# Four groups of the FFN down projection by seven half products, placed between the up products

## The diff under test

- The down product of two rows and eight chunks is computed by seven half products too (dP1 to dP7): the 2 rows against two halves of four chunks, and the tokens as two interleaved halves. Each has 2 column pieces of 268 columns in layer 0 (260 in layer 1) and 4 chunks: 8 matmuls, 56 in all.
- These seven stand between the up products of the cycle instead of behind P7, and start one cycle later (LAG).
- ScalarE copies three partial sums of each pair of rows out of PSUM (`snap_d`), VectorE adds four results into the row buffers (`staged`), and GpSimd adds the three copies to them (`row_sums`).
- VectorE makes four sums of weight quarters for each pair (`down_sums`), and for each group of chunks sums of the activations (`act_sums`).
- The sums of the up weights are made in the cycle that uses them, in one set of buffers, where they were made one cycle ahead in two. The up rows, too, are kept in three buffers in place of four.
- Seven weight buffers in place of six; the down weights are loaded between the two up tiles of their cycle; GpSimd's descriptor memory is set to 4096 bytes.

The core of the diff:

```diff
-NWB = 6
+NWB = 7
...
+LAG = 2
...
-    n = j - FST[1] - 1
+    n = j - FST[1] - LAG
...
-                out += [("w_up", l * 2 * FC + j, 1, 0, KC), ("w_up", l * 2 * FC + FC + j, 1, 0, KC)]
+                out += [("w_up", l * 2 * FC + j, 1, 0, KC)]
                 if down_pair(j) is not None:
                     g, m = down_pair(j)
                     out += [("w_down", l * KC + m, 2, FST[g], FGS[g])]
+                out += [("w_up", l * 2 * FC + FC + j, 1, 0, KC)]
...
-    nc = bass.Bass("TRN2", target_bir_lowering=False)
+    nc = bass.Bass("TRN2", target_bir_lowering=False, dynamic_dma_scratch_size=4096)
...
-        wsum = lambda j, i: Hb(WSUM_O + (3 * (j % 2) + i) * 512, 1024)
+        wsum = lambda i: Hb(WS_O + i * 512, 1024)
...
+        def d_x(l, q, k0, nk, side):
+            lo = fb(l, 0)[0]
+            return CT[l][:, FST[q] % 16 + k0:FST[q] % 16 + k0 + nk, lo:W].rearrange("p k (c s w) -> p k c s w", c=2, s=2)[:, :, :, side, :]
+
+        def d_sum(l, i):
+            n = 8 * wd(l)
+            t = {1: rstd_t[:, 0:n // 2].bitcast(BF16), 2: Hb(T2_O, n), 4: Hb(T4_O, n)}[i]
+            return t.rearrange("p (k c w) -> p k c w", k=4, c=2)
+
+        d_snap = lambda l, i: Uf(DSN_O + (i - 1) * (ROW // 2), 2 * wd(l)).rearrange("p (c w) -> p c w", c=2)
+        d_wsum = lambda i: Ub(DS2_O, 512) if i == 2 else Hb(DS1_O if i == 1 else DS4_O, 512)
...
                 for cur, prev, _ in cycles():
+                    part = down(l, cur, wdn, turn) if cur is not None and down_pair(cur) is not None else {}
                     if cur is not None:
                         P1(cur)
                     else:
@@ -767,29 +799,79 @@
                         filler()
                     if prev is not None:
                         P3(prev)
+                    if part:
+                        part["dP1"]()
                     if cur is not None:
                         P6(cur)
+                    if part:
+                        part["dP2"]()
+                        part["dP6"]()
                     if prev is not None:
                         P4(prev)
+                    if part:
+                        part["dP7"]()
+                        part["dP5"]()
                     if cur is not None:
                         P2(cur)
+                    if part:
+                        part["dP4"]()
+                        part["dP3"]()
+                    if cur is not None:
                         P5(cur)
                         P7(cur)
-                        if down_pair(cur) is not None:
-                            z = (0, 4, 6)[turn[0] % 3]
-                            down(l, cur, (2, 3, z, z + 1, 2, 3))
-
-            def down(l, j, where):
-                i = next(number)
-                for (q, m, b), at in zip(tiles_of(j), where):
-                    lo, hi = fb(l, b)
-                    key = (l, "down", q, m, b)
-                    old = banks.take_at(key, at)
-                    p.wait_ge(*banks.free(old, signals))
-                    w = weights(i)
+
+            def down(l, j, wdn, turn):
+                q, m = down_pair(j)
+                n, at = wd(l), {}
+
+                def w(k):
+                    return wb_t[:, wdn[j] % NWB, 512 * k:512 * k + 512]
+
+                def product(name, out, lhs, rhs, first):
+                    for c in range(2):
+                        for k in range(4):
+                            ins = e.matmul(out[:, c, 0:n], lhsT=lhs[:, 128 * k:128 * k + 128], rhs=rhs[:, k, c, :], start=first and k == 0, stop=k == 3, skip_group_check=not first)
+                    ins.then_inc(*filled.up(l, name, j))
+
+                def dP1():
+                    weights(wdn[j])
                     p.wait_ge(*v_act.at(l, FST[q] + FGS[q] - 1))
-                    chain(ps_t[:, at, 0:hi - lo], range(FGS[q]), lambda k: w[:, m % 2, k, :], lambda k: CT[l][:, (FST[q] + k) % 16, lo:hi], True, key)
-                filled.note("w", i)
+                    at["D"] = pair_of_banks((l, "D", j), 2)
+                    product("dP1", at["D"], w(0), d_x(l, q, 0, 4, 0), True)
+
+                def dP2():
+                    at["Y"] = pair_of_banks((l, "Y", j), (0, 4, 6)[turn[0] % 3])
+                    product("dP2", at["Y"], w(1), d_x(l, q, 4, 4, 0), True)
+
+                def dP6():
+                    p.wait_ge(*a_quad.at(l, "d1", j))
+                    p.wait_ge(*v_dsum.at(l, j, 2))
+                    p.wait_ge(*v_dt.at(l, q, 2))
+                    product("dP6", at["D"], d_wsum(2), d_sum(l, 2), False)
+
+                def dP7():
+                    at["Z"] = pair_of_banks((l, "Z", j), (0, 4, 6)[turn[0] % 3])
+                    p.wait_ge(*v_dsum.at(l, j, 3))
+                    p.wait_ge(*v_dt.at(l, q, 3, 3))
+                    product("dP7", at["Z"], w(2), d_x(l, q, 0, 4, 1), True)
+
+                def dP5():
+                    p.wait_ge(*a_quad.at(l, "d2", j))
+                    p.wait_ge(*v_dt.at(l, q, 1))
+                    product("dP5", at["D"], d_wsum(1), d_sum(l, 1), False)
+
+                def dP4():
+                    p.wait_ge(*v_down.at(l, "22", j))
+                    p.wait_ge(*v_dt.at(l, q, 4))
+                    product("dP4", at["Z"], w(3), d_sum(l, 4), False)
+                    filled.note("w", wdn[j])
+
+                def dP3():
+                    p.wait_ge(*a_quad.at(l, "d3", j))
+                    p.wait_ge(*v_dsum.at(l, j, 4))
+                    product("dP3", at["D"], d_wsum(4), d_x(l, q, 4, 4, 1), False)
+
+                return {"dP1": dP1, "dP2": dP2, "dP6": dP6, "dP7": dP7, "dP5": dP5, "dP4": dP4, "dP3": dP3}
...
+            def snap_d(l, i, j):
+                a.wait_ge(*filled.at(l, {1: "dP1", 2: "dP6", 3: "dP5"}[i], j))
+                if down_pair(j - 1) is not None:
+                    a.wait_ge(*g_row.at(l, i, j - 1))
+                copied_quad(l, f"d{i}", j, d_snap(l, i), ps_t[:, 2:4, 0:wd(l)])
...
-            def staged(l, q, m, b):
-                lo, hi = fb(l, b)
-                key = (l, "down", q, m, b)
-                part = stg(slot_of[q, m], ROW)[:, lo - fb(l, 0)[0]:hi - fb(l, 0)[0]]
-                v.wait_ge(*filled.at(*key))
-                v.wait_ge(*s_in[slot_of[q, m]].at(l, q, m))
-                e.tensor_tensor(out=part, in0=bank_of(key)[:, 0:hi - lo], in1=part, op=ALU.add).then_inc(*v_down.up(*key))
-                banks.freed(key, v_down)
+            def staged(l, name, j):
+                (q, m), n = down_pair(j), wd(l)
+                r = slot_of[q, m + (name in ("21", "22"))]
+                part = d_row(l, r, name in ("12", "22"))
+                key = (l, {"11": "Y", "12": "D", "21": "Z", "22": "Z"}[name], j)
+                i = banks.of((*key, 0))
+                v.wait_ge(*filled.at(l, {"11": "dP2", "22": "dP7", "21": "dP4", "12": "dP3"}[name], j))
+                v.wait_ge(*s_in[r].at(l, q, m + (name in ("21", "22"))))
+                e.tensor_tensor(out=part, in0=ps_t[:, i:i + 2, 0:n], in1=part, op=ALU.add).then_inc(*v_down.up(l, name, j))
+                if name != "22":
+                    for c in range(2):
+                        banks.freed((*key, c), v_down)
+
+            def down_sums(l, j, only):
+                i = DOWN_TILE[l, j]
+                wf = wb_t[:, i % NWB, :]
+                a11, a12, a21, a22 = (wf[:, 512 * k:512 * k + 512] for k in range(4))
+                v.wait_ge(*s_w[i % NWB].at(i))
+                for n, before, out, x, y, op in ((1, "dP5", d_wsum(1), a21, a22, ALU.add), (2, "dP6", d_wsum(2), d_wsum(1), a11, ALU.subtract),
+                                                 (3, None, a21, a11, a21, ALU.subtract), (4, "dP3", d_wsum(4), a12, d_wsum(2), ALU.subtract)):
+                    if n not in only:
+                        continue
+                    if before and down_pair(j - 1) is not None:
+                        v.wait_ge(*filled.at(l, before, j - 1))
+                    if n > 1:
+                        v.wait_ge(*v_dsum.at(l, j, 2 if n == 4 else 1))
+                    e.tensor_tensor(out=out, in0=x, in1=y, op=op).then_inc(*v_dsum.up(l, j, n))
+
+            def act_sums(l, q, n, i=None):
+                j = FST[q] + FGS[q] + LAG
+                if n == 3:
+                    v.wait_ge(*v_act.at(l, FST[q] + 4 + i))
+                    if q == 0:
+                        v.wait_ge(*v_act.at(l, PLAIN - 1, 2))
+                    out, x, y, op = d_x(l, q, i, 1, 1)[:, 0], d_x(l, q, 4 + i, 1, 1)[:, 0], d_x(l, q, i, 1, 1)[:, 0], ALU.subtract
+                    e.tensor_tensor(out=out, in0=x, in1=y, op=op).then_inc(*v_dt.up(l, q, 3, i))
+                    return
+                if q:
+                    v.wait_ge(*filled.at(l, {1: "dP5", 2: "dP6", 4: "dP4"}[n], j - 1))
+                v.wait_ge(*(v_dt.at(l, q, 3, 3) if n == 2 else v_dt.at(l, q, 2)))
+                out, x, y, op = {2: (d_sum(l, 2), d_x(l, q, 0, 4, 1), d_x(l, q, 0, 4, 0), ALU.add),
```

(142 more changed lines are left out.)

24 lines of the change are left out of this document (12 added, 12 removed).

## What the kernel has to compute

```python
hn = rmsnorm(h, norm_ffn)
up = hn @ w_up                                   # 2048 -> 2 * 5632
upc, new_ffn = causal_dwconv(st_ffn, up, ffn_conv)   # width 3
h = h + (jax.nn.silu(upc[..., :D_FF]) * upc[..., D_FF:]) @ w_down   # 5632 -> 2048
```

## Where the time went without the edit

| | |
|---|---|
| Time, median of 2 runs | 2952.16 us (2952.02 to 2952.29) |
| Profiled execution | 2952.01 us, span of the slowest core 2950.4 us |
| Granted TensorE clock, mean of each core | 0.992 to 0.994 |
| TensorE busy | 2871.4 us (97%), 22,059 matmuls |
| VectorE busy | 1898.9 us (64%) |
| ScalarE busy | 963.8 us (33%) |
| GpSimd busy | 524.1 us (18%) |
| VectorE in the slices of layer 0 with down products (about 700 to 1300 us) | 6 to 7 tenths |
| TensorE on the chain that ended last | 90% of the span |

### One profiled run, no edit

How to read it: one execution, slowest core, us unless ns; L and a number is a source line. 1 busy time by engine, 2 the same in 40 slices (tenths; PEclk the granted TensorE clock), 3 DMA queues, 4 the chain that set the end, 5 groups by cost and what they waited for, 6 DMA issues and landing times.

```text
span 2950.4 us, 58949 instructions; the slowest of 8 cores (2941.4 to 2950.4 us)
## 1 busy us (share of the span) xinstructions
PE 2871.4 (97%) x22059; PEld 2069.0 (70%) x22059; DVE 1898.9 (64%) x3097; ACT 963.8 (33%) x1528; POOL 524.1 (18%) x751
## 2 busy tenths in 40 slices
PE   7899998999999999999999999999999999999997
PEld 4566665877777777766666666668787777777664
DVE  3475529777777676764545853478777777777456
ACT  4133122332232222345541412224232223223465
POOL 0130142000000000024322302400000000001531
PEclk9999999999999999999999999999999999999998
DMA  8634687468778778685356357755777887776833
GB/s 193 152 77 75 108 160 143 71 165 198 184 187 203 178 193 191 161 176 112 58 112 130 63 90 124 147 121 107 182 191 191 199 190 185 195 194 137 180 63 130
DMA packets 180871, 436.33 MB, mean 148 GB/s; under 512 B 41328, under 2 KB 76912, under 8 KB 180592
## 3 DMA queue, kind: packets, MB, share of 16 engines
q0 software_dynamic: 70016, 213.48, 42.2%
q1 hardware_dynamic: 105552, 212.10, 23.4%
q10 hardware_dynamic: 5024, 6.98, 0.9%
HBM read 535.62 MB, written 102.48 MB: 216 GB/s over the span
## 4 chain that ended last, share of the span: by engine, by line
PE 90%; DVE 3%; DMA 3%; ACT 1%; issue 1%; SPq 1%; DVEq 0%; POOL 0%; ACTq 0%; POOLq 0%
PE ps L478 47%; PE ps L710 35%; PE ps L673 6%; PE ps L579 1%; DMA wb<-w_up 1%; DMA h<-xT 1%; SPq L1820 1%; DVE xa L1393 0%; DVE h L1586 0%; DMA U<-hc 0%; DVE xb L1393 0%; DMA wb<-w_in 0%; DMA wb<-w_out 0%; ACT L911 0%; DVE U L1305 0%
## 5 line engine op out<-in xcount | busy, mean ns | idle before, releaser
L478 PE MATMUL ps<-xa,wb 128*128 128x364 bf16 (+7 forms) x4800 | 742.5, 314 | 27.8 <-DMA wb<-w_in 15.7
L478 PE MATMUL ps<-xb,wb 128*128 128x364 bf16 (+5 forms) x4800 | 737.1, 313 | 6.5 <-DMA wb<-w_up 3.5
L478 PEld LDWEIGHTS ps<-xa,wb 128*128 128x128 bf16 x4800 | 467.6, 98 | 283.9 <-issue 36.8
L478 PEld LDWEIGHTS ps<-xb,wb 128*128 128x128 bf16 x4800 | 468.2, 98 | 258.0 <-issue 10.9
L1494 DVE SCALAR_TENSOR_TENSOR h<-h,cstt 128x1056 f32<-128x1056 f32 (+1 forms) x328 | 426.0, 1299 | 66.7 <-ACT h L1082 49.1
L1045 ACT ACTIVATE h<-ps 128x540 f32<-128x540 f32 (+1 forms) x328 | 201.2, 614 | 769.1 <-PE ps L710 769.0
L1697 POOL DMA_DIRECT2D wb<-w_up x176 | 95.3, 541 | 1382.8 <-PE ps L710 1281.3
L710 PE MATMUL ps<-U,h 128*128 128x270 bf16 (+1 forms) x2624 | 332.0, 278 | 5.3 <-DVE xa L1541 4.2
L710 PEld LDWEIGHTS ps<-U,h 128*128 128x128 bf16 x2624 | 257.0, 98 | 53.4 <-issue 6.0
L1082 ACT ACTIVATE h<-h,cstt 128x1072 f32<-128x1072 f32 (+1 forms) x164 | 192.8, 1176 | 291.8 <-DVE h L1472 284.1
L1472 DVE TENSOR_TENSOR h<-ps,h 128x540 f32<-128x540 f32 (+1 forms) x164 | 116.2, 709 | 221.8 <-PE ps L710 206.1
(11 more groups left out here) (166 smaller groups left out, 2690.5 us busy)
## 6 DMA issues: line engine op xcount, KB each, us to landing
wb<-w_up POOLq DMA_DIRECT2D x176, 512.0 KB, 7.2
wb<-w_in POOLq DMA_DIRECT2D x68, 512.0 KB, 6.7
h<-hspill SPq DMA_DIRECT2D x64, 536.0 KB, 5.6
hspill<-h SPq DMA_DIRECT2D x64, 536.0 KB, 3.8
h<-hspill SPq DMA_DIRECT2D x64, 520.0 KB, 5.8
hspill<-h SPq DMA_DIRECT2D x64, 520.0 KB, 3.9
wb<-w_down POOLq DMA_DIRECT2D x64, 512.0 KB, 8.4
wb<-w_out POOLq DMA_DIRECT2D x32, 512.0 KB, 9.4
```

Of the source, the lines that this page charges most:

```text
L478: ins = e.matmul(out, lhsT=lhs(k), rhs=rhs(k), start=first and k == ks[0], stop=key is not None and k == ks[-1])
```

## Forecast, written ahead of the run

TensorE was taken to bound the kernel where the change acts; it sheds 32 x 0.83 + 32 x 0.81 = 52 us, against 8 us of new TensorE waits. Predicted 2908 us, range 2897 to 2932 us.

## Measured

Run time went up by 5.5%.

The kernel got slower: 3112 to 3115 us, against 2952.1 us before in the same comparison, a ratio of 1.055 (95% interval 1.0536 to 1.0563). The profiled execution took 3113.18 us, with a span of 3111.6 us on its slowest core.

A forecast was written before the change was run, and what follows sets the result against it.

The forecast's parts named there:

- TensorE sheds 52 us of matmul time: Down products in both layers: 56 shorter matmuls replace 48, saving 0.83 or 0.81 us each, 32 per layer, 52 us in all.
- VectorE goes from about 75% to near 88% and fits, with 8 us of new TensorE waits: VectorE's cycle: 2.2 us more work while the cycle shrinks from 20.2 to 19.4 us; 8 us of waits estimated over two layers.
- ScalarE's copies and GpSimd's sums "fit in their idle time": The new copies on ScalarE and sums on GpSimd were claimed to fit in those engines' idle time; no cost was given.
- The way to the other side: Weight loads held by descriptor memory or GpSimd's sums, or VectorE's order delaying TensorE: about 3004 us, slower by under 2%.
- The price of 96 us: The other side's cost from VectorE's order: TensorE waiting some 1.5 us in each of 64 cycles, added to 2908 us.

## Review

### Why the prediction was wrong

The change computes the down projection of four channel groups by seven half products between the up products. It was forecast at 2908 us (2897 to 2932), a gain of 1.5%; it took 3112 us, 5.5% more than the 2952 us before.

**The main cause.** It is where the three adds into the residual rows, which the change gives to GpSimd in every cycle, stand in GpSimd's order. Behind the load of the down weights, which waits for P7, the last up product of a cycle, they run for 3.89 us just when VectorE makes the first sum of up weights for the next cycle. That sum takes up to 4.92 us instead of 0.68. The change makes these sums in the cycle that uses them, and TensorE waits for them before the up product P6, 60 times in 64 cycles and 122.5 us in all; whether sums made a cycle ahead would have absorbed the hold is not shown. With nothing changed but these adds issued before that load, as soon as VectorE's third result is in its row buffer, the kernel took 2905.7 us; with them moved to VectorE, 2900.5 us. That is the whole difference of 207 to 212 us from the 3112 measured, and both times lie in the forecast range.

**TensorE sheds 52 us of matmul time: right.** Two products of eight matmuls of 268 columns start 0.91 us apart, 114 ns a matmul, where 115 was forecast. With the adds early TensorE was busy for 2819.4 us, 52.0 less than the 2871.4 before. With the adds on VectorE the kernel is 1.8% faster than before (2900.5 us against 2954.2 in the same comparison), 54 us.

**VectorE goes from about 75% to near 88% and fits, with 8 us of new TensorE waits: right in size once the adds are out of the way.** With the adds early VectorE is busy 84% of the stretch from 700 to 1250 us (465 of 550 us; before 72%), and TensorE was idle for 85.1 us, 6 more than the 79.0 before. In the kernel as measured VectorE did not keep ahead, but not for its load: with its new sums cut to a few columns and the adds where the change has them it still took 3077 us.

**ScalarE's copies and GpSimd's sums "fit in their idle time", at no cost: for GpSimd's sums, the step that failed.** GpSimd had the time (25% busy over the span). What was not asked is what its adds do to others while they run and when they finish. Two things, each of which was measured apart:

- They hold up VectorE's sums of two bfloat16 operands from SBUF. With the rows completed early by adds of one column and three adds of full width on other data at the old place, the kernel took 3044 us, 138 above the one with early adds, though these three took 3.16 us in place of 3.89. The Trainium skill, page SBUF — State Buffer, section "SBUF: two separate sides", says that VectorE and GpSimd share one pair of ports, that an operation of VectorE in a two-port mode, or one with two inputs in SBUF against an operation of GpSimd that reads SBUF, and the one of GpSimd exclude each other, and that whichever starts first keeps the pair for its whole instruction. The traces agree with the exclusion (4.92 us against 0.68). A VectorE add with one input in PSUM took 0.72 us beside the adds, as it does without them. In length the runs differ from the page, and they decide: the sum waited for all three adds, though its record begins 0.47 us before theirs.
- They hold the rows. With the adds cut to one column at the same place, so that no weight sum was held (0.68 us), the kernel still took 3032 to 3043 us, since VectorE waited 168 us for rows that were stored and fetched late. The two costs do not add up in the kernel as measured: while the held sum makes the cycle long, the rows arrive nearly in time (7.5 us of such waits).

**The clock, not in the forecast.** The spans of the kernel as measured and of the one with early adds are 3111.6 and 2904.5 us. Of the 207 us between them TensorE's idle time makes 144 (228.8 against 85.1) and its busy time 63 (2882.8 against 2819.4), with the same matmuls. In 30 of the 60 cycles with a wait of about 2 us before the up product P6, the granted clock went to half, 1.2 GHz, for about 3 us. With waits of at most 1.5 us there (the three adds of 3.16 us) no P6 ran slow, and the busy time was 2839.9; so some 43 of the 63 us go with the clock, an estimate from these two busy times. What decides between the cycles with and without the drop is not shown.

**The way to the other side** named GpSimd's sums, but as a delay of the weight loads, and VectorE's order with waits of 1.5 us a cycle, 3004 us in all. TensorE has no new wait for weights. It did wait for VectorE's weight sums, 2.1 us in most cycles, but because GpSimd held them up. TensorE's waits for the adds that free PSUM banks (24.3 us, 36 times) and the clock came on top. The price of 96 us was half of the 204 us that lie between 2908 and 3112.

### What to carry to other kernels

An engine's idle time is not a place to put work before asking which of its neighbours' instructions it will run beside and what waits for its results: with the same three adds the kernel took 2906 or 3112 us, 7% more, depending on one position in a queue. In an in-order queue, work behind an item that waits for a late event inherits that wait, so free-standing work goes ahead of it. When an instruction of one shape has two durations in a profile, look at what runs on the other engines during the long one, and after removing that cause look for the one it hid.

### What the runs showed of the hardware

- A VectorE sum of two bfloat16 operands from SBUF was held through a whole run of three GpSimd instructions (3.89 us), and did not get in between them; it ended 0.56 us after the last. Its record begins 0.47 us before that of the adds. It shows as one long instruction of VectorE, not as a wait.
- Three GpSimd adds of 536 float32 columns took 3.89 us with two different operands and 3.16 us with one tile as both operands and result.
- GpSimd's issue of a weight load (0.71 us) did not hold the sum: with the adds cut to one column, a sum that began 0.25 us into the issue took 0.68 us.
